# Key pages loaded in attention's last head, and routing tables made in the expert stage

## The diff under test

Attention's last head also loads the first three key groups and the first state, and stores the decode queries. For that the ring of the expert up weights is split from the ring of the down weights and lies under attention's tiles, which become views of it; the decode queries and new keys of attention are copied on GpSimd at the start of the combined stage. There VectorE transposes the three groups first, and makes its masks after the first unit's other inputs. Routing ends with the list of rows. Gate weights, tables and the lists of targets are made in the expert stage; all gathers are issued there; TensorE lists the weights between the first and the second slot, and the second slot's rows are turned into banks of their own.

```diff
 # attention, SP, after the last head
             sp.wait_ge(stored, 32 * HEADS + 1)
+            sp.wait_ge(q_ready, HEADS)
+            sp.wait_ge(k_ready, HEADS)
+            sp.wait_ge(saved, HEADS * 3 + 1)
+            sp.dma_start(m.qd.rearrange("n p m -> p n m"), m.early_q[:, :, :, :].rearrange("p n h t -> p n (h t)")).then_inc(m.qd_out, 16)
+            sp.wait_ge(m.pages_in, 16)
+            sp.wait_ge(w_ready, HEADS * NZ + 1)
+            for g in range(KEY_RING):
+                load_keys(sp, a, m, g, page_numbers(nc, a, m, g))
+            sp.wait_ge(scored, HEADS * 16)
+            load_states(sp, a, m, 0)
             sp.wait_ge(head_done, HEADS + 1)
+def load_keys(sp, a, m, g, pages):
+    kc = a.cache_k[0, :, :, :, :].rearrange("n p h e -> n p (h e)")
+    for j, page in enumerate(pages):
+        sp.dma_start(m.keys[:, g % KEY_RING, j, :], kc[page, :, :]).then_inc(m.k_in[g % KEY_RING], 16)
 # combined stage, SP
-            for g in range(KR):
-                load_keys(g)
-            sp.dma_start(qd.rearrange("n p m -> p n m"), m.qbd[:, :, :, :].rearrange("p n h t -> p n (h t)")).then_inc(qd_out, 16)
-            load_keys(KR)
             sp.wait_ge(qd_out, 16)
             load_queries(0)
+            next_key_group(KR)
             load_v(sp, 1)
-            load_states(sp, 0)
             sp.wait_ge(m.mix_stored, (HEADS - 1) * 16)
             sp.wait_ge(m.last_mix_stored, 16)
+            sp.wait_ge(q_moved, 2)
             for g in range(VR):
                 load_values(g)
 # combined stage, GpSimd
+            pool.tensor_copy(m.qbd[:, :, :, :], m.early_q[:, :, :, :]).then_inc(q_moved, 1)
+            pool.tensor_copy(m.kS[:, :, :], m.early_k[:, :, :]).then_inc(q_moved, 1)
 # combined stage, VectorE
-            masks()
+            for g in range(KR):
+                keys(0, g)
             queries(0)
             dve.wait_ge(pool_step, 9)
             cumulate(0)
             with_keys(0)
             for lv in range(1, LEVELS):
                 subs(0, lv)
-                if lv > 2:
-                    keys(0, lv - 3)
+                if lv == 3:
+                    keys(0, KR)
+            masks()
 # output projection and routing, SP
-            load_expert(sp, a, m, 0)
+            for n in range(2):
+                load_up(sp, a, m, n)
             sp.wait_ge(w_split, KD)
-            load_expert(sp, a, m, 1)
+            for n in range(2):
+                load_down(sp, a, m, n)
 # routing, GpSimd
-            pool.wait_ge(from_ready, 1)
-            for i in range(EARLY):
-                pool.indirect_dma_start(xb[:, i, :], None, m.hn_rows,
-                                        bass.IndirectOffsetOnAxis(ap=m.slot_from[:, i:i + 1], axis=0)).then_inc(m.x_in[i], 16)
 # routing, VectorE: all that stood behind the list of rows goes to the expert stage
             do(dve.tensor_scalar(m.slot_from[:, :], someone[:, :], 1.0, 0.0, ALU.subtract, ALU.max))
-            dve.sem_inc(from_ready, 1)
-            do(dve.tensor_tensor(weight[:, :, :], weight[:, :, :], valid[:, :].unsqueeze(1).to_broadcast([128, TOP, TILES]), ALU.mult))
...
-            do(dve.tensor_tensor(m.slot_w[:, :], half_weight[:, :], m.ps[:, 3, 2 * SLOTS:3 * SLOTS], ALU.add))
 # experts, SP
-            sp.wait_ge(x_turned, EARLY)
+            sp.wait_ge(w_listed, 1)
             load_expert(sp, a, m, RING - 1)
...
+            sp.wait_ge(tables_ready, 1)
             next_up(RING)
 # experts, GpSimd
-            for i in range(EARLY, XR):
+            for i in range(XR):
                 gather(i)
 # experts, TensorE
+        def turned_bank(i):
+            return 6 if i == 1 else 0
             def turn_x(i, full):
                 pe.wait_ge(x_in[i % XR], i // XR * 16 + 16)
-                if i:
+                if i >= 2:
                     pe.wait_ge(xt_ready, i)
+            def list_weights():
+                for j in range(TOP):
+                    pe.wait_ge(w_placed, j + 1)
+                    for t in range(TILES):
+                        ins = pe.matmul(m.ps[:, 5, 0:3 * SLOTS], row_of[j][:, t, :],
+                                        weight_of[j][:, t, :, :].rearrange("p c s -> p (c s)"),
+                                        start=(j == 0 and t == 0), stop=(j == TOP - 1 and t == TILES - 1))
+                ins.then_inc(w_listed, 1)
             turn_x(0, True)
             for i in range(SLOTS + 2):
+                if i == 1:
+                    list_weights()
+                    pe.wait_ge(tables_ready, 1)
+                if i == 2:
+                    pe.wait_ge(slots_ready, 1)
 # experts, VectorE
+            # tables: cumf, last, twice, m.cum, rank, over, ef, m.tile_expert, m.tile_ring
+            dve.sem_inc(tables_ready, 1)
+            # weight, parts (5 operations)
             turn(0)
-            for i in range(SLOTS):
+            for j in range(TOP):
+                for c in range(3):
+                    step(dve.tensor_tensor(weight_of[j][:, :, c, :], at_slot[j],
+                                           parts[:, j, :, c].unsqueeze(2).to_broadcast([128, TILES, SLOTS]), ALU.mult))
+                step.wait()
+                dve.sem_inc(w_placed, 1)
+            turn(1)
+            # empty, m.slot_to, empty, m.slot_sample
+            hidden(0)
+            dve.wait_ge(w_listed, 1)
+            # half_weight, half_weight, m.slot_w
+            dve.sem_inc(slots_ready, 1)
+            for i in range(1, SLOTS):
```

More of the change, by code:

```diff
@@ L132, in build @@
         m.pages = m.mixS[0:1, 0:DB * PAGES // NS, :].bitcast(I32).rearrange("p a b -> p (a b)")
+        m.k_in = [ctx.enter_context(nc.semaphore(f"d_k_in{n}")) for n in range(KEY_RING)]
+        m.s_in, m.qd_out = ctx.enter_context(nc.semaphore("h_s_in")), ctx.enter_context(nc.semaphore("d_qd_out"))
+        m.qd = nc.dram_tensor("qd", (DB, 128, HEADS * 32), F32, kind="Internal").ap()
         m.wo_in = [ctx.enter_context(nc.semaphore(f"m_wo_in{c}")) for c in range(4)]
@@ L165, in build @@
             m.n2w_k = sb("n2w_k", [128, KD])
+            m.nobody, m.someone = sb("nobody", [128, SLOTS // 4, 4]), sb("someone", [128, SLOTS])
+            m.upto_e, m.extra = sb("upto_e", [128, NE]), sb("extra", [128, 1])
+            m.half, m.half_up = (sb(n, [1, (SLOTS + 1) // 2, 2]) for n in ("half", "half_up"))
+            m.weight, m.valid = sb("weight", [128, TOP, TILES]), sb("valid", [128, TILES])
             m.expert_in = [late.enter_context(nc.semaphore(f"expert_in{r}")) for r in range(RING)]
@@ L176, in mix_places, with list_places @@
     return wst, mixA, xb
+def list_places(m):
+    spare = [x.bitcast(BF16) for x in (m.down_ring[:, 3 * DOWN:4 * DOWN], m.ring[:, 3 * UP + 2 * D:3 * UP + 4 * D])]
+    ends = [0]
+    for n in (128, SLOTS, 2 * SLOTS, 3 * SLOTS):
+        ends.append(ends[-1] + TILES * n)
+    row_of, at_slot, number_of, weight_of = ([x[:, ends[i]:ends[i + 1]] for x in spare] for i in range(4))
+    row_of = [x.rearrange("p (t n) -> p t n", t=TILES) for x in row_of]
+    at_slot = [x.rearrange("p (t s) -> p t s", t=TILES) for x in at_slot]
+    number_of = [x.rearrange("p (t c s) -> p t c s", t=TILES, c=2) for x in number_of]
+    weight_of = [x.rearrange("p (t c s) -> p t c s", t=TILES, c=3) for x in weight_of]
+    return row_of, at_slot, number_of, weight_of
 def out_rows(a, k):
@@ L217, in load_down, with decode_places, page_numbers, load_states @@
     e, r = n % NG * EG + n // NG, n % RING
-    down = m.ring[:, RING * UP + r * DOWN:RING * UP + r * DOWN + DOWN].rearrange("p (f n) -> p f n", f=FC)
+    down = m.down_ring[:, r * DOWN:r * DOWN + DOWN].rearrange("p (f n) -> p f n", f=FC)
     wd_d = a.w_down[0, :, :, :].rearrange("e (k p) n -> e p k n", p=128)
     sp.dma_start(down, wd_d[e, :, :, :]).then_inc(m.expert_in[r], 16)
+def decode_places(m):
+    ends = [0]
+    for n in (KEYS_AT, KEY_RING * PG * 512, DB * 128, DB * 128):
+        ends.append(ends[-1] + n)
+    V, K, Ss, Sn = (m.ring[:, ends[i]:ends[i + 1]] for i in range(4))
+    V = V.rearrange("p (r j e) -> p r j e", r=VALUE_RING, j=PG)
+    K = K.rearrange("p (r j e) -> p r j e", r=KEY_RING, j=PG)
+    Ss, Sn = (x.rearrange("p (b v) -> p b v", b=DB) for x in (Ss, Sn))
+    return V, K, Ss, Sn
+def page_numbers(nc, a, m, g):
+    _, pages = nc.values_load_multi_w_load_instructions(
+        m.pages[0:1, g * PG:g * PG + PG], engines=[mybir.EngineType.SP], min_val=0,
+        max_val=a.cache_k.shape[1] - 1)
+    return pages
+def load_keys(sp, a, m, g, pages):
+    kc = a.cache_k[0, :, :, :, :].rearrange("n p h e -> n p (h e)")
+    for j, page in enumerate(pages):
+        sp.dma_start(m.keys[:, g % KEY_RING, j, :], kc[page, :, :]).then_inc(m.k_in[g % KEY_RING], 16)
+def load_states(sp, a, m, h):
+    sp.dma_start(m.states[:, :, :], a.state_hgrn[0, :, h, :, :].rearrange("b k v -> k b v")).then_inc(m.s_in, 16)
 def column(v, n):
@@ L254, in project_phase @@
         wh, wl = sb("p_wh", [128, 2, KD, 128], F32R), sb("p_wl", [128, 2, KD, 128], F32R)
```

(84 more changed lines are left out.)

135 lines of the change are left out of this document (69 added, 66 removed).

## What the kernel has to compute

```python
h = x + W_out[ DiffAttn(n1(x)) | HGRN2(n1(x)) ]
y = h + HierMoE(n2(h))     # top-1 group of 4, then top-2 of its 4 experts

past_k = cache_k[l][page_table].reshape(dec_batch, past_len, DA_HEADS, 2, DA_HEAD_DIM)
s_past = einsum("bqhmd,bshmd->bhmqs", q, past_k)      # decode: 16 pages of 128 keys per sample
a = softmax(s)[map 0] - lam * softmax(s)[map 1]

expert_id = g_idx[..., None] * EXPERTS_PER_GROUP + top_i
w_pair = softmax(top_v) * g_w
h = silu(xn @ w_gate[e]) * (xn @ w_up[e])              # 16 experts, FF = 256
y += sum over the chosen e of w_pair * (h @ w_down[e])
```

## The kernel as it stood

| what | value |
|---|---|
| median of 3 runs | 1319.72 us (1317.49 to 1323.42) |
| profiled execution, its own time | 1331.89 us |
| its span in the profile | 1330.3 us |
| TensorE (PE) busy | 1130.9 us, 85% |
| weight load (PEld) busy | 843.3 us, 63% |
| VectorE (DVE) busy | 576.8 us, 43% |
| ScalarE (ACT) busy | 468.3 us, 35% |
| GpSimd (POOL) busy | 302.2 us, 23% |
| mean granted TensorE clock | 0.91 of full speed |

### One profiled run, no edit

How to read it: one execution, slowest core, us unless ns; L and a number is a source line. 1 busy time by engine, 2 the same in 40 slices (tenths; PEclk the granted TensorE clock), 3 DMA queues, 4 the chain that set the end, 5 groups by cost and what they waited for, 6 DMA issues and landing times. The chain is left out here.

```text
span 1330.3 us, 24213 instructions
## 1 busy us (share of the span) xinstructions
PE 1130.9 (85%) x9100; PEld 843.3 (63%) x9100; DVE 576.8 (43%) x1023; ACT 468.3 (35%) x884; POOL 302.2 (23%) x320
## 2 busy tenths in 40 slices
PE   6989999799999999267878688799928999998885
PEld 6989999577787878145656465588714444443342
DVE  5412021454545554688787875512172222223221
ACT  8011100454545444466767673423210111111111
POOL 4300000000000000322322321623001333335543
PEclk9989999699998999678787878899958999999998
DMA  7320310302122030799998978563426689784211
GB/s 202 98 64 15 98 34 4 94 34 99 48 70 76 17 114 18 233 338 338 297 339 279 330 263 298 172 226 125 156 77 252 212 280 278 253 298 101 56 26 22
DMA packets 138288, 210.56 MB, mean 158 GB/s; under 512 B 24173, under 2 KB 81070, under 8 KB 134082
## 3 DMA queue, kind: packets, MB, share of 16 engines
q1 hardware_dynamic: 118306, 171.88, 38.6%
q0 software_dynamic: 17856, 33.21, 9.5%
q10 hardware_dynamic: 2016, 3.93, 0.8%
HBM read 179.68 MB, written 60.82 MB: 181 GB/s over the span
## 5 line engine op out<-in xcount | busy, mean ns | idle before, releaser
L2427 PE MATMUL ps<-ring,e_xgT 128*128 x400 | 183.0, 612 | 14.6 <-issue 14.6
L2427 PEld LDWEIGHTS ps<-ring,e_xgT 128*128 128x128 f32 x400 | 76.4, 196 | 105.8 <-issue 105.8
L700 PE MATMUL ps<-xh,a_wh 128*128 128x384 f32 (+1 forms) x288 | 100.9, 350 | 6.2 <-ACT a_ro L858 3.4
L700 PE MATMUL ps<-xl,a_wh 128*128 128x384 f32 (+1 forms) x288 | 96.9, 337 | 0.0
L700 PE MATMUL ps<-xh,a_wl 128*128 128x384 f32 (+1 forms) x288 | 96.7, 336 | 0.0
L2459 PE MATMUL ps<-ring,e_hT 128*128 x200 | 90.2, 594 | 3.5 <-ACT e_hT L2502 1.8
L2497 ACT ACTIVATE e_sg<-ps 128x256 f32<-128x256 f32 x32 | 12.2, 381 | 224.9 <-PE ps L2427 224.9
L2384 POOL DMA_INDIRECT out_y_prompt<-e_oE,slot_to x32 | 50.5, 1577 | 155.9 <-issue 125.8
L1263 POOL TENSOR_TENSOR h_X<-h_X,h_q 128x256 f32<-128x256 f32 (+1 forms) x56 | 44.8, 813 | 178.3 <-ACT h_X L1531 125.4
L2533 DVE TENSOR_TENSOR e_hid<-e_sg,ps 128x256 f32<-128x256 f32 x32 | 13.4, 419 | 162.1 <-ACT e_sg L2497 162.1
L398 PE MATMUL ps<-p_wvh,xh 128*128 128x256 f32 (+1 forms) x288 | 81.4, 283 | 0.4 <-POOL xl L352 0.4
(11 more groups left out here) (390 smaller groups left out, 2499.6 us busy)
## 6 DMA issues: line engine op xcount, KB each, us to landing
ring<-in_cache_k SPq DMA_DIRECT2D x128, 256.0 KB, 4.2
ring<-in_cache_v SPq DMA_DIRECT2D x128, 256.0 KB, 5.5
ring<-in_w_gate SPq DMA_DIRECT2D x16, 1024.0 KB, 6.3
ring<-in_w_up SPq DMA_DIRECT2D x16, 1024.0 KB, 10.2
ring<-in_w_down SPq DMA_DIRECT2D x16, 1024.0 KB, 9.6
zT<-a_zs POOLq DMA_DIRECT2D x12, 544.0 KB, 3.0
aw<-in_w_in SPq DMA_DIRECT2D x12, 512.0 KB, 3.8
p_wv<-in_w_in SPq DMA_DIRECT2D x8, 512.0 KB
```

Source lines behind the costliest of these rows:

```text
L700: ins = pe.matmul(m.ps[:, 7, 0:w0], left[:, n, k, :], right[:, k, c0:c0 + w0], start=(k == 0 and j == 0), stop=(k == KD - 1 and j == 2))
L2427: ins = pe.matmul(m.ps[:, 2 + u, :], xgT[:, u, k, :], up_k[:, bass.ds(r, 1), :, k, :].squeeze(1), start=(k == 0), stop=(k == KD - 1))
```

## Measured

Faster: a run takes 0.71% less time than it did.

The changed kernel took 1315.3 us (median of 16 runs, 1308.02 to 1320.45) against 1324.38 us for the kernel before (16 runs); the ratio is 0.9929, 95% interval 0.9910 to 0.9949, which is 9.4 us with a range of 6.8 to 11.9 us.

A forecast was written before the change was run, and what follows sets the result against it. TensorE and VectorE were taken to set the pace away from the two borders, with TensorE bounding the experts. The sum was 3 + 4 = 7 us, with a little more from earlier scores: 1312 us, range 1306 to 1319.

The forecast's parts named there:

- the border into the combined stage: Start of the combined stage: three early key groups let transposes fill VectorE's opening while gate loads land; 3 us taken.
- the border into the experts: Routing's end: 8.8 us of VectorE work moves behind the border; some 5.5 us less two listings, near 4 us.
- the two listings of the weights on TensorE: Expert stage: two listings of 0.90 us each now stand in TensorE's stream and reduce the gain of some 5.5 us.
- only its idle time can go: Combined stage: VectorE's work stays the same, so only idle goes: 0.54 and 2.44 us for keys, about 1 us other.
- the term of about 1 us: Combined stage: estimated VectorE idle time, waiting for other engines' first results, that can go; about 1 us.
- the reason for the 2.44 us: Combined stage, next unit: VectorE's 2.44 us idle for keys at 588.04 us can go with three key groups resident.
- The risks that were named: Both borders: exposed gathers take 8 us rather than 4 and the query copy holds GpSimd; about 1327 us, slower 0.06.

## Review

### Why the prediction was right, and what one of its terms left out

The forecast was 1312 us, 0.9942 of the 1319.72 us known then, by 3 us at the border into the combined stage and 4 us at the border into the experts. The kernel took 1315.3 us, 0.9929 of the time of the kernel before, which took 1324.38 us beside it: 9.4 us faster, in the forecast direction and inside the range of 1306 to 1319 us. That range was set from 1319.72 us, the median of three runs; with 16 runs the kernel before lies 4.7 us higher.

**The main cause** is two gains that add up. With the routing and expert part alone changed (and page numbers read once, as before) the kernel took 0.9968 of the time before, 4.2 us less. With the attention and combined part alone changed it took 0.9956, 5.8 us less. Together that is 10 us, and 9.4 us were measured. Each part has an interval of some 3 to 4 us to either side: both gains are clear of zero, but which one is larger is open, since by the medians they are 5.7 and 4.4 us.

**The border into the experts: right.** Routing ends with the list of rows that the gathers use, and the gate weights and tables behind it moved into the expert stage. It was said that the tables and weight splits would hide under the gathers, that the first expert matmuls would start some 5.5 us sooner, and that the two listings of the weights on TensorE would take 1.8 us of it. Measured from the end of the row list, the first expert matmuls start after 9.75 us instead of 15.38 us, 5.6 us sooner, and after 9.7 to 10.5 us in all six profiles with this part. VectorE was done with the tables and splits, 4.5 us of work, 2.7 us before the rows were turned. TensorE bounds the experts (busy for 287 of the 305 us from 1005 us on, before), so the lead lasts: some 180 us on, the start of the same slot's matmuls is still 5.8 us ahead (180.64 us from the end of the row list before, 174.88 us after). To the end of the last scatter it is 333.3 us before and 325.9 to 331.0 us in the six profiles with this part, 4.9 us less on average. The listings took 0.55 us each, not 0.90 us, since they now run between expert matmuls, at the higher clock level (granted 1.00, against 0.50 before). In the whole this part gave 4.2 us (1.2 to 7.3 us) where 4 were forecast.

**The border into the combined stage: right that idle time goes, wrong in what makes it go.** The step was "only its idle time can go": with three key groups resident VectorE's waits for keys, 0.54 and 2.44 us, would go, and about 1 us of its waits for other engines. Of that 4.0 us the forecast took 3. The time of this part (5.8 us, 1.9 to 9.8 us) doesn't exclude 3. Both waits for keys did go, but two things in the step failed.

The first is the term of about 1 us. VectorE's wait for ScalarE's results of the second unit alone fell from 0.48 + 1.99 us to 0.41 us, by 2.06 us. It is most of the 2.3 us by which all waits up to the first unit's maximum (VectorE's reduction of that unit's decode scores) shrank, from 5.72 us to 3.45 us. The cause is VectorE's new order (transposes of the first three key groups at once, masks last): the sub-levels of the scan, which ScalarE waits for, now come before the masks. ScalarE begins its second unit 24.3 to 24.9 us after attention's end in the three profiles with the new order and 27.1 to 28.2 us after it in the five with the old one, two of which have the keys early.

The second is the reason for the 2.44 us. Those were keys of the second unit, which aren't among the three groups loaded early, and with the keys early but VectorE in its old order VectorE still waited 2.40 us for them. SyncE waits there for the first transposed key group before it may load the fourth, and 16 value loads and the second unit's keys stand behind that wait; the DMA engines moved 106 GB/s from 543 to 559 us, against 276 GB/s in the changed kernel. In the changed kernel the first transposes come at once, and SyncE issues the second unit's keys 23.5 us after attention's end instead of 36.3 us. At the second unit's maximum the lead was 2.6, 4.9 and 4.2 us in the three profiles with the new order. The Trainium skill, page Perfetto Trace Analysis, section What "DMA-bound" means, names the issuing engine's sequencer as one of the bounds, seen as a track full of DMA slices. With the keys early and the order old, the trace shows another case: the issuing engine's track was empty from 543.2 to 559.6 us, because it stood at a wait.

So the early keys by themselves showed no gain: with them loaded early but VectorE in its old order the kernel took 0.9989 of the time before (0.9962 to 1.0016), although it had the expert part's change too. Part of what it lacks may be the second reading of page numbers, which it shares with the changed kernel. That the order pays once the keys are there is shown, by 0.9929 against 0.9989 with nothing else changed; that the new order needs the early keys is not, as the new order with the old loads was not run.

**The risks that were named** didn't come: the copies on GpSimd took 1.03 and 0.39 us, and GpSimd then waited 5.61 us for ScalarE; the gathers' rows were there for TensorE 5.7 us after the row list (982.66 - 976.98), 4.4 us after the first gather was issued.

**What the first two traces seemed to say and didn't.** Their combined stages were 295.8 and 283.8 us long, which looks like 12 us for the early keys. The changed kernel profiled once more had 289.1 us, and a kernel with the change at the combined stage undone 286.7 us. Five of those 12 us already lie between two profiles of one program.

**Open:** how much of the gain at the combined stage, in the time of the whole kernel, is ScalarE's earlier start and how much the release of the load queue. Moving the values ahead of the fourth key group, in the old order, gave 0.9945 (0.9909 to 0.9981), with the expert part's 0.9968 inside that interval. Its second unit was shorter, 28.45 us from maximum to maximum against 29.85 us before, but its first was longer, so that the lead at the second unit's maximum was only 0.4 us (68.84 us against 69.20 us), and its time can't be put down to the queue.

### What to carry to other kernels

When loads are brought forward, follow the issuing engine's program to the next wait: a ring that is full earlier only moves the standstill, unless what empties the ring is brought forward too. Work at the tail of a stage that the next stage doesn't need for its first tile can hide under that stage's first loads; cost it from the end of what is really needed to the first bound instruction on either side. Compare the starts of single units and not the lengths of long stages when one program's stage varies by 5 us between two profiles.

### What the runs showed of the hardware

TensorE's clock made one unit of an unchanged program 3.8 us longer in one profile than in another (38.79 against 34.97 us). From the start of the unit (VectorE's maximum) to its first matmuls with the state the two ran alike (15.9 and 15.8 us). In the longer one TensorE had just been idle for 3.88 us behind VectorE, and the granted clock fell to 0.50, the lower of its two levels (1.2 GHz), while the matmuls that followed ran; in the shorter one it had been idle for 1.34 us, and the clock stayed at 1.00 (2.4 GHz) from 686 to 701 us. The Trainium skill, page TensorE: Matmul & The Clock Gate, section What's actually happening, says that the moment of such a change depends on where a free-running count of the chip stands and so differs from run to run; the idle time before the fall differs here too, so these two profiles don't tell which of the two it was.

Reading page numbers into SyncE's registers is not free: about 2 us for a group of four (a gap of 2.0 us against 0.18 us without it), and with three groups read twice the kernel with the expert part alone changed took 1.0021 of the time before instead of 0.9968; the intervals of those two just meet, and the traces show 3.3 us of it at the second unit's maximum (72.57 against 69.25 us).
